# Router logits from raw rows, the first expert pick from normed rows, and the last blocks by column halves, in a two-block transformer kernel

### What is the reference?

```python
x = layer_norm(ALPHA * x + mix, ln1_g[1], ln1_b[1])       # mix: output projection of the attention
logits = einsum('bsd,de->bse', x, w_router)               # 8 experts
top_logits, top_idx = top_k(logits, 2)
gates = softmax(top_logits) spread over the 8 experts
out = zeros_like(x)
for e in range(8):
    out = out + gates[..., e:e + 1] * swiglu(x, w_gu[e], w_down[e])   # 1024 -> 2 x 2816 -> 1024
x = layer_norm(ALPHA * x + out, ln2_g[1], ln2_b[1])
```

### What was edited?

1. GpSimd multiplies the router weights by the norm's gain and offset; the logits are formed from the unnormed rows, `rr * (x @ (g*W - mean(g*W))) + sum(b*W)`. Transposes and router products stand between the blocks of the output projection.
2. The first pick takes rows that are normed but not yet multiplied by the gain; gain and offset are applied to the picked tiles, where they are per-partition scalars.
3. The finished rows (gain, offset, high and low parts, residual) are made in steps between the blocks of the first expert, for the later picks.
4. Gates, transposed ones and the read of the flag are made behind the first block of the first expert.
5. The last four blocks of the last expert run first for the left column half, then for the right one; the left half is spread and added meanwhile. The closing norm takes its variance from `bn_stats`, and stands in the branch that is taken when there is no second round.

```diff
 # pe_layer1
-        finish(pe_rows(q, ("o", 1), 8, "o1", mix2, lambda k: paired("moba", k)))
-        pe_norm(q, "a1", xv)
+        last = row_banks(1, 1)
+        for key, k0 in pe_rows(q, ("o", 1), 8, "o1", mix2, lambda k: paired("moba", k)):
+            if key == (0, 1) and k0 == 4:
+                pe_router_sums(q)
+            if key == (1, 0) and k0 == 4:
+                pe_raw_turned(q, (0, 1), (0, 1))
+                pe_raw_turned(q, (2, 3), (0, 1))
+            if key == last[0] and k0 == 4:
+                pe_raw_turned(q, (4, 5, 6, 7), (0,))
+                two = [B.take(q, "logits", c) for c in range(2)]
+                for k in range(4):
+                    for c in range(2):
+                        pe_logits(q, two, c, k)
+            if key == last[1] and k0 == 0:
+                for k in range(4, 8):
+                    pe_logits(q, two, 0, k)
+                pe_raw_turned(q, (4, 5), (1,))
+        pe_logits(q, two, 1, 4)
+        pe_logits(q, two, 1, 5)
+        pe_place(q, 0)
+        pe_raw_turned(q, (6, 7), (1,))
+        pe_stir(q, "sums", 2)
+        pe_logits(q, two, 1, 6)
+        pe_logits(q, two, 1, 7)
...
 # act_layer1
-        act_norm_roots(q, "a1")
-        for k in range(8):
-            q.wait_ge(("ps", "turned", "a1", k - k % 2))
-            q.e.activation(yT[:, k, :], turned_part("a1", k), ACT.Identity, bias=vcol("ln1_b_2", 8 + k), scale=vcol("ln1_g_2", 8 + k)).then_inc(*q.did(("yT", "a1", k)))
+        act_root_ahead(q)
+        act_raw_turned(q, (0, 1), (0, 1))
+        act_raw_turned(q, (2, 3), (0, 1))
+        act_norm_root(q, "a1", 0)
+        act_raw_turned(q, (4, 5, 6, 7), (0,))
+        act_normed(q, 0, 0)
+        act_token_high(q, 0, 0)
+        act_normed(q, 0, 1)
+        act_token_high(q, 0, 1)
+        act_raw_turned(q, (4, 5), (1,))
+        act_raw_turned(q, (6, 7), (1,))
+        act_norm_root(q, "a1", 1)
+        for hf in range(2):
+            act_normed(q, 1, hf)
+            act_token_high(q, 1, hf)
+        act_high(q, first_expert + NHI - 2)
...
 # dve_layer1
-            if k0 == 4:
-                dve_rows_summed(q, "o1", hf, "a1", lambda c: [("y", "b0", c)])
-        for _ in dve_both_weighed(q, "a1"):
-            pass
+            if k0 == 4 and hf == 0:
+                dve_rows_summed(q, "o1", 0, "a1", lambda c: [("y", "b0", c)])
+                dve_router_weights(q)
+        for r in (2, 3):
+            dve_rows_added(q, "o1", r, 0, "a1", ("y", "b0", 0))
+        dve_rows_root(q, "a1", 0)
+        dve_shift(q, 0)
+        dve_rows_added(q, "o1", 2, 1, "a1", ("y", "b0", 1))
+        token_low(q, 0, 0)
+        token_low(q, 0, 1)
+        dve_top_two(q, 0)
+        dve_rows_added(q, "o1", 3, 1, "a1", ("y", "b0", 1))
+        dve_rows_moments(q, "a1", 1)
+        dve_place(q, 0)
+        dve_pick_ones(q, main, 0, 0, (0,))
+        dve_rows_inverse(q, "a1", 1)
+        dve_shift(q, 1)
...
 # pe_router: the logits and both places go, this is left
+        pe_stir(q, "sel", 6)
+        pe_place(q, 1)
...
+        pe_stir(q, "pick", 5)
...
 # dve_router
+        dve_top_two(q, 1)
+        dve_place(q, 1)
+        for y in range(2):
+            dve_pick_ones(q, main, 0, y, (1,))
+        for hf in range(2):
+            token_low(q, 1, hf)
...
+    def dve_token_rows(q):
...
+            q.e.tensor_tensor(xv[:, c, part], xv[:, c, part], moe_gains[:, 0, part], ALU.mult).then_inc(*q.did(("scaled", c, hf)))
...
+            q.e.tensor_tensor(xv[:, c, part], xv[:, c, part], moe_gains[:, 1, part], ALU.add).then_inc(*q.did(("y", "a1", c, hf)))
...
+            dve_split(q, xt[c].hi[:, part], xt[c].lo[:, part], xv[:, c, part], ("ythi", c, hf), ("yt", c, hf))
...
+        for step, n in ((scaled, 0), (offset, 0), (scaled, 1), (offset, 1), (low, 0), (scaled, 2), (offset, 2), (low, 1), (scaled, 3), (offset, 3), (low, 2), (low, 3)):
+            step(*QUARTERS[n])
+            yield
...
+    def pe_pick_normed(q):
+        q.wait_ge(("pm", "w", 0))
+        for k in range(8):
+            ps = B.take(q, "w", "xs", 0, k)
+            for part in range(2):
+                for c in range(2):
+                    q.wait_ge(("xt" if part else "xthi", c, k // 4))
+                    src = (xt[c].hi, xt[c].lo)[part]
+                    t = q.e.matmul(ps[:, 0:2 * P], src[:, k * P:(k + 1) * P], pm[:, c, :], start=(part + c == 0), stop=(part + c == 2))
...
+    def dve_pick_normed(q):
+        for k in range(9):
+            if k % 2:
+                ps, y, g, b = picked(k)
+                q.wait_ge(("ps", "w", "xs", 0, k))
+                q.e.tensor_scalar(y, ps, g, b, ALU.mult, ALU.add).then_inc(*q.did(("xsy", k)))
+            if k:
+                dve_split(q, xs2.hi[:, k - 1, :], xs2.lo[:, k - 1, :], picked(k - 1)[1], ("xshi", "w", 0, k - 1), ("xs", "w", 0, k - 1))
+    def act_pick_normed(q):
+        for k in range(8):
+            ps, y, g, b = picked(k)
+            if k % 2:
+                act_split(q, xs2.hi[:, k, :], y, ("xsy", k), ("xshi", "w", 0, k))
+            else:
+                q.wait_ge(("ps", "w", "xs", 0, k))
+                q.e.activation(y, ps, ACT.Identity, bias=b, scale=g).then_inc(*q.did(("xsy", k)))
+                q.e.activation(xs2.hi[:, k, :], ps, ACT.Identity, bias=b, scale=g).then_inc(*q.did(("xshi", "w", 0, k)))
...
 # pe_down
+        skewed = range(14, 22, 2) if x == 7 else ()
         for f0 in range(0, 22, 2):
...
+            for hf in range(1 if f0 in skewed else 2):
+                pe_down_half(q, R, x, f0, hf, ps)
+        for f0 in skewed:
+            if f0 == 18:
+                pe_spread_half(q, R, x, 0)
+            pe_down_half(q, R, x, f0, 1, ps)
...
 # the end of pe, dve and act
-        beside(q, dve_experts)
-        q.stage("last")
-        dve_last(q)
+        ended(q, dve_experts, dve_last)
```

More of the change, by code:

```diff
@@ L576, in emit @@
     gtmp = [at(17920 + SEQ * j, SEQ) for j in range(4)]
-    xt = pair_at(4096, 2, 1024)
+    xt = [pair_at(4096 + 2048 * c, 1024) for c in range(2)]
     lg, m8b, gt2, oh = at(8192, 2, 8), at(8208, 2, 8), at(8224, 2, 8), at(8240, 2, 2, 8)
@@ new lines, in pe_layer1, with raw_bank, pe_raw_turned @@
+        pe_logits(q, two, 1, 4)
[5 more added lines that the diff above has]
+        pe_logits(q, two, 1, 7)
+        q.mark("layer1")
+    def raw_bank(k, c):
+        if k < 4:
+            return ("raw", "v", k - k % 2)
+        return ("raw", "v", 4, 0) if c == 0 else ("raw", "v", k - k % 2, 1)
+    def pe_raw_turned(q, ks, cs):
+        ps = B.take(q, *raw_bank(ks[0], cs[0]))
+        n = 0
+        for k in ks:
+            for c in cs:
+                q.wait_ge(("v", "a1", k // 2, c))
+                t = q.e.transpose(ps[:, n * P:(n + 1) * P], xv[:, c, k * P:(k + 1) * P], ident)
+                n += 1
+        t.then_inc(*q.did(("ps", *raw_bank(ks[0], cs[0]))))
@@ new lines, in act_raw_turned, with pe_logits @@
+    def act_raw_turned(q, ks, cs):
+        key = raw_bank(ks[0], cs[0])
+        n = len(ks) * len(cs) * P
+        a, b = cs[0] * P, (cs[-1] + 1) * P
+        q.wait_ge(("ps", *key))
+        q.e.copy(yT[:, ks[0]:ks[-1] + 1, a:b], shaped(B(*key)[:, 0:n], (len(ks), b - a))).then_inc(*q.did(*[("vT", k, c) for k in ks for c in cs]))
+        B.drop(key, ("vT", ks[0], cs[0]))
+    def pe_logits(q, two, c, k):
+        q.wait_ge(("vT", k, c), ("gwr",))
+        t = q.e.matmul(two[c][:, 0:8], yT[:, k, c * P:(c + 1) * P], wr[:, k, :], start=(k == 0), stop=(k == 7))
+        if k == 7:
+            t.then_inc(*q.did(("ps", "logits", c)))
@@ new lines, in pool_router_weights, with pe_router_sums @@
+    def pool_router_weights(q):
+        q.wait_ge(("in", "router"), ("end", "mlp", "dve"))
+        for k in range(8):
+            q.e.tensor_scalar(bwr[:, k, :], wr[:, k, :], vcol("ln1_b_2", 8 + k), None, ALU.mult).then_inc(*q.did(("bwr",)))
+        q.wait_ge(("bwr",))
+        for k in range(8):
+            q.e.tensor_scalar(wr[:, k, :], wr[:, k, :], vcol("ln1_g_2", 8 + k), None, ALU.mult).then_inc(*q.did(("gwr0",)))
+    def pe_router_sums(q):
+        q.wait_ge(("bwr",), ("gwr0",))
+        ps = B.take(q, "router", "sums")
+        q.e.matmul(ps[:, 0:64], ones, flat(wr), start=True, stop=True)
+        q.e.matmul(ps[:, 64:128], ones, flat(bwr), start=True, stop=True).then_inc(*q.did(("ps", "router", "sums")))
@@ new lines, in dve_router_weights @@
+    def dve_router_weights(q):
+        ps = B("router", "sums")
+        q.wait_ge(("ps", "router", "sums"))
+        q.e.tensor_reduce(wsum, ps[:, 0:64].rearrange("p (k e) -> p e k", e=8), AX, ALU.add).then_inc(*q.did(("wsum",)))
+        q.e.tensor_reduce(wbias, ps[:, 64:128].rearrange("p (k e) -> p e k", e=8), AX, ALU.add).then_inc(*q.did(("wbias",)))
+        B.drop(("router", "sums"), ("wbias",))
+        q.wait_ge(("wsum",))
+        q.e.scalar_tensor_tensor(out=wr, in0=wsum.unsqueeze(1).to_broadcast([P, 8, 8]), scalar=-1.0 / 1024, in1=wr, op0=ALU.mult, op1=ALU.add).then_inc(*q.did(("gwr",)))
```

(168 more changed lines are left out.)

197 lines of the change are left out of this document (113 added, 84 removed).

### What did one profiled run look like?

The page is one execution under the profiler, slowest core; times in us unless marked ns, Lnnn a source line. Parts: engine busy times, 40 slices in busy tenths (PEclk is TensorE's granted clock), DMA queues, the critical chain, the costliest instruction groups (busy, mean ns, idle before and its releaser), DMA issues.

```text
span 1866.6 us, 26784 instructions
## 1 busy us (share of the span) xinstructions
PE 1810.5 (97%) x11434; PEld 1626.3 (87%) x11434; DVE 1393.0 (75%) x1621; ACT 1073.5 (58%) x1188; POOL 119.8 (6%) x123
## 2 busy tenths in 40 slices
PE   9999999999999999999998899999999999999997
PEld 8999988999998898998896788888888888888885
DVE  6796387566665466655675789898989898889887
ACT  7653344545554444543344477777767677777674
POOL 2353152000000000000010000000000000000000
PEclk9999989999999999999998799999999999999999
DMA  8332224455655454665553289989998999899993
GB/s 285 107 103 69 91 91 136 154 197 178 195 180 190 162 178 150 201 203 169 170 181 113 90 309 370 374 312 377 351 379 309 377 352 379 322 364 368 359 371 138
DMA packets 258983, 438.91 MB, mean 235 GB/s; under 512 B 10309, under 2 KB 131736, under 8 KB 258728
## 3 DMA queue, kind: packets, MB, share of 16 engines
q1 hardware_dynamic: 258856, 437.11, 67.1%
HBM read 436.04 MB, written 1.05 MB: 234 GB/s over the span
## 4 chain that ended last, share of the span: by engine, by line
PE 85%; DVE 5%; ACT 2%; issue 1%; POOL 0%; DVEq 0%; ACTq 0%; POOLq 0%
PE bank L435 25%; PE bank L433 25%; PE bank L434 25%; PE bank L2886 1%; PE bank L2833 1%; PE bank L1785 1%; DVE ring_r L423 1%; PE bank L2396 1%; PE bank L1331 1%; PE bank L1323 1%; ACT arena L2418 1%; DVE arena L1693 0%; DVE arena L1581 0%; PE bank L1336 0%; PE bank L2984 0%
## 5 line engine op out<-in xcount | busy, mean ns | idle before, releaser
L423 DVE TENSOR_TENSOR ring_r<-ring,hi_ring 128x2048 fp32r<-128x2048 f32 x403 | 910.3, 2286 | 261.8 <-ACT hi_ring L408 261.6
L408 ACT CAST hi_ring<-ring 128x2048 fp32r<-128x2048 f32 x406 | 761.4, 1904 | 151.7 <-PE bank L435 147.4
L433 PE MATMUL bank<-hi_ring,arena_r 128*128 128x512 f32 (+1 forms) x1542 | 573.9, 372 | 0.0
L434 PE MATMUL bank<-ring_r,arena_r 128*128 128x512 f32 (+2 forms) x1550 | 572.9, 370 | 0.0
L435 PE MATMUL bank<-hi_ring,arena_r 128*128 128x512 f32 (+1 forms) x1542 | 572.1, 371 | 0.0
L433 PE MATMUL bank<-ring_r,hi_ring 128*128 128x256 f32 (+1 forms) x1400 | 400.6, 286 | 6.0 <-DVE ring_r L423 2.7
L434 PE MATMUL bank<-ring_r,hi_ring 128*128 128x256 f32 (+1 forms) x1400 | 395.7, 283 | 0.0
L435 PE MATMUL bank<-ring_r 128*128 128x256 f32 (+1 forms) x1400 | 395.7, 283 | 0.0
L434 PEld LDWEIGHTS bank<-ring_r,arena_r 128*128 128x128 f32 (+1 forms) x1550 | 291.7, 188 | 51.6
L435 PEld LDWEIGHTS bank<-hi_ring,arena_r 128*128 128x128 f32 x1542 | 290.6, 188 | 50.5
L433 PEld LDWEIGHTS bank<-hi_ring,arena_r 128*128 128x128 f32 x1542 | 290.7, 188 | 50.2
(11 more groups left out here) (397 smaller groups left out, 1621.9 us busy)
## 6 DMA issues: line engine op xcount, KB each, us to landing
ring<-in_w_gu_moe SPq DMA_DIRECT2D x176, 1024.0 KB, 6.2
ring<-in_w_down_moe SPq DMA_DIRECT2D x88, 1024.0 KB, 5.5
ring<-in_w_in SPq DMA_DIRECT2D x31, 1024.0 KB, 5.4
ring<-in_w_gu_dense SPq DMA_DIRECT2D x22, 1024.0 KB, 5.2
ring<-in_w_up SPq DMA_DIRECT2D x16, 1024.0 KB, 5.4
ring<-in_w_down SPq DMA_DIRECT2D x16, 1024.0 KB, 5.0
ring<-in_w_in_a SPq DMA_DIRECT2D x10, 1024.0 KB, 5.6
ring<-in_w_down_dense SPq DMA_DIRECT2D x10, 1024.0 KB, 5.1
```

The source lines that it names most:

```text
L408: q.e.copy(hi_ring[:, b:b + m], ring[:, a:a + m]).then_inc(*q.did(("hi", of.tag, i)))
L423: q.e.tensor_tensor(ring_r[:, a:a + m], ring[:, a:a + m], hi_ring[:, b:b + m].bitcast(F32), ALU.subtract).then_inc(*q.did(("lo", of.tag, i)))
L433: q.e.matmul(ps, a[0], b[0], start=first, stop=False)
L434: q.e.matmul(ps, a[0], b[1], start=False, stop=False)
```

### How fast was the old version?

| | |
|---|---|
| median of 3 runs | 1872.31 us (1871.34 to 1874.65) |
| the profiled execution: its own time | 1868.43 us |
| the profiled execution: span | 1866.6 us |
| mean granted TensorE clock | 0.985 of full speed |
| TensorE busy | 1810.5 us (97%) |
| VectorE busy | 1393.0 us (75%) |
| ScalarE busy | 1073.5 us (58%) |
| share of the chain that ended last | PE 85%, DVE 5%, ACT 2%, issue 1% |
| weights of the experts | 264 transfers of 1 MB |

### What was predicted before the run?

TensorE was taken as the limit from the first expert on, so time could come only from the gap (19.2 us for 23.4, 4.2 won) and the end (about 1.8 won): 1866.3 us, range 1860.5 to 1870.5.

### Did it help?

Change in run time: -0.43%.

The changed kernel takes 1863.6 us (median of 7 runs, 1862.6 to 1868.43), the kernel before 1872.31 us (median of 7, 1868.89 to 1877.2). The ratio is 0.9957 with a 95% interval of 0.9943 to 0.9971: faster by 0.43%, some 8 us.

The account below looks back on a forecast made before the run.

Parts of the forecast that it names:

- TensorE is the limit on both sides of the gap: From the first expert on TensorE bounds the kernel: busy all 46 us from 1120 to 1166, at clock 1.00.
- Router work moves, it does not vanish: about 6 us more in the projection: Between projection matmuls: 14 transposes 1.9 us, 24 product instructions 3 to 5 us, sums 0.4 us; about 6 us together.
- The gap of about 12.3 us, with the pick at its old 6.4 us: Last projection matmul to first expert matmul: vector steps plus a low-clock pick, about 12.3 us; 4.2 us won in all.
- perhaps 2 more if the stirring matmuls keep the clock up: In the gap: perhaps 2 us won beyond the 4.2 us, if stirring matmuls hold TensorE's clock.
- the terms given for them: Behind the last projection matmul: 1.9 us to the inverse root, 2 top two, 1.2 place and ones, 0.6 split.
- The end, 1.8 us won through the column halves: Kernel's end: left half spread and added during the last matmuls, two adds and half a cast less, about 1.8 us won.
- 7 us more VectorE work in the first expert, little of it felt: First expert: twelve half-row passes of some 0.6 us, VectorE having about 3 us free in 46; little expected to reach TensorE.
- The feared loss: Expert 0: VectorE late on low halves, TensorE waits 5 us, clock drops about 5 us: near 1877 us; slower 0.06.
- the sum had 0.9: Gate columns and transposed ones, 0.9 us, only move from the gap to behind the first expert's first block.

### Why was the prediction right, and which of its terms were mis-sized?

The prediction said 1866.3 us, 6.0 us less than before; the kernel took 1863.6 us, 8.7 us less by the medians and 8.0 by the ratio 0.9957 (0.9943 to 0.9971).

**The main cause** is the gap, the stretch between the last output-projection matmul and the first expert matmul: 23.4 us before, 9.8 after. Router work and waits left it together: TensorE waited 5.0 us there before and 0.2 us after. With stirring matmuls (on constants, their result unread) in the waits that are left, the clock no longer fell either: 17.1 us ran at the lower level, 0.50 of full speed, before and none after, in this kernel and in two others with the same gap. Of the 13.6 us, 4.8 are waits and 2.4 the pick (the 32 matmuls that gather the first experts' tokens) at full clock; much of the rest is router work that comes back in the projection at half its old price.

Two of the parts are each needed for it. With the transposes and router products put back behind the projection, and the rest of the change in place, the gap was 20.8 us and the kernel about as slow as before (ratio 0.9995, 0.9983 to 1.0007). With the rows finished ahead of the pick it was 20.8 us again and the kernel slower than before (1.0021, 1.0005 to 1.0036). In both the clock fell to half inside the gap. Their losses, 7 and 12 us, add up to more than the change won, so they are no shares of it. Nor are they the price of the moved work alone: in both, VectorE came to the second half's last sum late, 7.3 and 2.9 us behind the last projection matmul for 0.2 us in the changed kernel, as it stood behind steps of the first half in VectorE's order.

**TensorE is the limit on both sides of the gap.** Right: 97% busy before and after, and the expert stretch at full clock.

**Router work moves, it does not vanish: about 6 us more in the projection.** Right in kind, too high: 3.4 us in the profiled pair, 4.5 us between kernels whose projections ran equally long at the low clock (25.2 against 29.7 us, and 24.1 against 28.6). The router products take 0.10 us each at full clock, below the 0.12 to 0.20 us assumed.

**The gap of about 12.3 us, with the pick at its old 6.4 us "since the clock will still be low there".** This is the step that missed: the gap was 9.8 us and the pick 4.07 us, at full clock. The prediction named this as "perhaps 2 more if the stirring matmuls keep the clock up" and left it out of the sum. The steps of VectorE and ScalarE ahead of the pick were counted well: the terms given for them add up to 5.7 us, and the pick started 5.9 us behind the last projection matmul. So the whole miss of 2.5 us is the clock of the pick. Without the stirring matmuls the pick took 5.92 us and the gap 11.4 us, so they are worth 1.6 us of it; even then the pick did not take the old 6.4 us, as the clock rose again within it (0.64 on average). Stirring matmuls alone, in the kernel before, shortened the gap by only 2.4 us and the kernel by 3.4 us (0.9982, 0.9968 to 0.9995): the clock fell all the same, and the stirring matmuls, at 0.23 us each, then held up the places and the pick by 2.4 us.

The Trainium skill, page TensorE: Matmul & The Clock Gate, section "HAM oscillation — how this bites in real kernels", says that waits between bursts of matmuls put TensorE back to its lower clock. The trace of the kernel before agrees in direction: 17.1 us at 0.50 behind a wait of 1.5 us, and with two more of 2.1 and 1.4 us in it, all shorter than the waits in that section's example. With stirring matmuls in these places the clock fell behind one wait of 0.4 us, so by the measurement waits are not all that counts here.

**The end, 1.8 us won through the column halves.** The number was right by luck, and its reason mostly wrong. The tail, from the last down-projection matmul to the end, went from 15.2 to 13.4 us, in three parts that the two traces show. Up to the end of the last add it took 4.9 us before and 3.6 after, since the left half's adds had left it: 1.3 us won. From there to the closing norm VectorE stood idle for 1.9 us before and not at all after: 1.9 us won by the branch, which the prediction did not see. The closing norm itself and the store, with moments in place of sums and squares, took 8.3 us before and 9.7 after: 1.4 us lost. Two single executions agree. With the branch ahead of the closing norm again the tail was 15.9 us, 2.4 us of them idle time of VectorE behind the jump. With the column halves taken out it was 15.1 us, but the stretch ahead of it 1.4 us shorter, so what the halves win in the tail they cost, within what these runs resolve, ahead of it.

The Trainium skill, page Runtime: NRT & Kernel Launch, section "Instruction fetch mechanics", says that a taken branch whose target is not among the fetched instructions must wait for them. By that rule a jump over the second round's code waits, and the 2.4 us that came with the old branch order agree with it; that it is the fetch and nothing else no run here shows.

**7 us more VectorE work in the first expert, little of it felt.** Right, a little low: the twelve passes took 8.2 us, VectorE went from 84.4 to 93.0 us busy in the first expert's 97 us, and TensorE's only wait there was 0.4 us for a low half. The feared loss, 5 us of waits with another clock drop, did not come. But the stretch of all experts grew by 3.6 us where the sum had 0.9: places and gate columns behind the first block (1.2 us), the column halves (1.4 us), that wait, and some 0.6 us that no run accounts for.

So the total came nearer than its terms did. In the profiled pair the forecast sum of -6.0 us became -8.4: the projection took 2.6 us less than forecast and the gap 2.5 us less, while the experts took 2.7 us more, and these partly cancel.

### What carries over to other kernels?

A gap on TensorE costs its waits and then the low clock for what comes behind them, so price the work in it at the clock that it will have: the same 32 matmuls took 6.4 us at the low clock and 4.1 at the full one. Parts of such a change cannot be priced one by one: take one out and nearly all may be gone, as a step that comes late also holds up what stands behind it in its engine's order. Stirring matmuls are not free where they come too late: at the low clock each took 0.23 us, twice its full-clock time, and they held up the work behind them. And look for "issue" time ahead of a stage behind a branch: putting the usual case into the straight path removed 1.9 us of idle time here, more than the reordering that was meant for the tail won in it (1.3 us, with 1.4 us lost ahead of it).

### What did the runs show of the hardware?

In the kernel before with stirring matmuls added, TensorE was busy 20.6 of the gap's 21.0 us by the trace, and the clock still stood at 0.50 from 1070 to 1076 us: a TensorE that the trace shows as busy, with 8-column products and short stirring matmuls, was no guard against the fall. In the changed kernel, and in two more with the same gap of 9.8 us, it did not fall at all; there the pick starts 5.9 us behind the last projection matmul, and 15.4 us behind it in the kernel before with stirring.

Executions of one and the same code reach the projection at times that lie up to 8.4 us apart (1027.9 and 1036.2 us), and their stretches at the low clock differ (in the first 93 us the mean clock was 0.98 in one and 0.96 in the other). A comparison of two traces by their spans alone was 4 us off here; cut at common points of TensorE's work it came to 8.4 us, near the 8.0 to 8.7 of the runs.
